# Turning activations with VectorE's 32x32 blocks and a DRAM scratch instead of TensorE

## The edit

Five kinds of data (qa, f, q, gb, and the softmax weights in two halves p0 and p1) are no longer turned by TensorE. VectorE transposes their 32x32 blocks into eg or eg2, which lie unused at that time. GpSimd stores each of the four bands of 32 partitions into a DRAM scratch of 512 KB with a DMA of its own (runs of 1 KB), waits for them, and loads the scratch back with one DMA (4 KB for each partition), in an order that leaves every block in its turned place. ScalarE, VectorE and TensorE then read it from SBUF. There are 24 such round trips. The steps of the users are moved back, the first scores from step 4 to 6, the products with the values from 16 and 28 to 21 and 33, the f steps from 9 and 26 to 14 and 31, and so on; the PSUM banks of the turns and the 16 copies of pT out of PSUM fall away.

```diff
@@ -326,6 +332,24 @@
         out_ready = sem("out_ready")
         out_stored = sem("out_stored")
 
+        TURNED = ("qa", "f", "p0", "q", "gb", "p1")
+        turned_rows = [nc.dram_tensor(f"turned_rows{i}", [P, 4, 256], F32, kind="Internal")
+                       for i in range(NG * len(TURNED))]
+
+        blocks = (eg, eg2)
+
+        def turn_number(kind, j):
+
+            return len(TURNED) * j + TURNED.index(kind)
+
+        def turned_block(tile, m0, nm):
+
+            return tile.rearrange("p b (m c) -> p m b c", c=32)[:, m0:m0 + nm]
+
+        def flat_rows(tile):
+
+            return tile[:].rearrange("p t (b x) -> p (t b) x", b=2)
+
         def count(value, r=0, per=0):
 
...
@@ -495,9 +511,10 @@
         PROJ = [at(TAIL, "proj", 0, c) for c in range(4)]
 
         I_END, OG_END, GA_END = ([at(HEAD, kind, j) + 8 - H0[j] for j in range(NG)] for kind in ("i", "og", "ga"))
-        SCORES, PV1, ATT_END = (4, 16), 28, 31
-
-        F_TURN, Q_TURN, DECAY, KE_TURN = (9, 26), (17, 28), (20, 35), (25, 40)
+        SCORES, VALUES, ATT_END = (6, 18), (21, 33), 36
+
+        F_TURN, Q_TURN, DECAY, KE_TURN = (14, 31), (22, 34), (25, 37), (31, 43)
+        TURN_AT = {"qa": -4, "f": 9, "p0": 12, "q": 17, "gb": 20, "p1": 24}
 
         SS, V, Y, R, NR = 0, 8, 10, 12, 14
...
+        def by_blocks(tile):
+
+            return tile[:].rearrange("p (m b c) -> p m b c", m=4, b=4)
+
+        def by_tile(tile, t):
+
+            return turned_block(flat_rows(tile), 0, 8).rearrange("p (k t) b c -> p t k b c", t=TT)[:, t]
 
         def four(ap):
...
+            def store_turned(kind, j):
+
+                i = turn_number(kind, j)
+                pool.wait_ge(blocks_turned, 2 * (i + 1))
+                rows_ = turned_rows[i].rearrange("(c i) b x -> b i c x", c=4)
+                for b in range(4):
+                    pool.dma_start(rows_[b], flat_rows(blocks[i % 2])[32 * b:32 * b + 32]).then_inc(blocks_stored[i % 2], 16)
+
+            def load_turned(kind, j):
+
+                i = turn_number(kind, j)
+                if kind == "p0" and j:
+                    pool.wait_ge(full(("pv", j - 1, 1)), nth(("pv", j - 1, 1)))
+                if kind == "p1":
+                    pool.wait_ge(full(("pv", j, 0)), nth(("pv", j, 0)))
+                pool.wait_ge(blocks_stored[i % 2], 64 * (i // 2 + 1))
+                to, landed = {"qa": (flat_rows(zb), qaT_landed), "f": (flat_rows(za), fT_landed), "q": (flat_rows(zb), qT_landed),
+                              "gb": (flat_rows(sgb), gbT_landed)}.get(kind, (pT[:].rearrange("p b h k c -> p b (h k c)"),
+                                                                         pT_landed))
+                pool.dma_start(to, turned_rows[i][:]).then_inc(landed, 16)
+
+            for j in range(NG):
+                for kind in TURNED:
+                    store_turned(kind, j)
+                    load_turned(kind, j)
+
 
         @block.tensor
...
-            def weights_turn(j, t, g):
-                name = ("pT", j, t, g)
-                pe.wait_ge(pn_ready, 2 * (2 * j + t) + g + 1)
+            def weighted_values(j, t):
+
+                name = ("pv", j, t)
+                pe.wait_ge(pT_landed, 16 * (2 * j + t + 1))
                 signal, value = bank_free(name)
                 pe.wait_ge(signal, value)
-                for i in range(4):
-                    hh, pair = i // 2, 2 * g + i % 2
-                    mm = pe.transpose(bank(name)[:, i * P:(i + 1) * P], pr[:, pair, hh, 0:P], ident[:])
-                mm.then_inc(full(name), 1)
-
-            def weighted_values(j, t):
-
-                name = ("pv", j, t)
-                pe.wait_ge(pT_out, 2 * (2 * j + t + 1))
-                signal, value = bank_free(name)
-                pe.wait_ge(signal, value)
-                parts_ = ((0, slice(0, P)),) if t == 0 else ((V_MIXED, slice(0, CHUNK)), (V_LATE, slice(CHUNK, P)))
-                for v, qs in parts_:
+                parts_ = ((0, slice(0, 4)),) if t == 0 else ((V_MIXED, slice(0, 2)), (V_LATE, slice(2, 4)))
+                for v, bs in parts_:
                     for hh in range(2):
-                        mm = pe.matmul(four(bank(name)[hh * HD:(hh + 1) * HD, :])[:, :, qs], vv[:, v, j, :],
-                                       pT[:, hh, :, qs], start=True, stop=True, skip_group_check=True)
+                        out_ = bank(name)[hh * HD:(hh + 1) * HD, :].rearrange("p (k b c) -> p k b c", k=4, b=4)
+                        mm = pe.matmul(out_[:, :, bs], vv[:, v, j, :], pT[:, bs, hh].rearrange("p b k c -> p k b c"),
+                                       start=True, stop=True, skip_group_check=True)
                 mm.then_inc(full(name), 1)
 
...
@@ -844,31 +882,12 @@
                         turn(("kT", t), lambda i: gate[:, t, i * P:(i + 1) * P])
                 for j in range(NG):
                     a, h = n - A0[j], n - H0[j]
-                    if a == -3:
-                        for t in range(TT):
-                            pe.wait_ge(qa_rotated, 2 * j + t + 1)
-                            turn(("qaT", j, t), lambda i: zb[:, t, i * P:(i + 1) * P])
                     for t in range(TT):
                         if a == SCORES[t]:
                             scores(j, t)
-                            if t == 1:
-                                weighted_values(j, 0)
-                        for g in range(2):
-                            if a == SCORES[t] + 7 + 2 * g:
-                                weights_turn(j, t, g)
-                    if a == PV1:
-                        weighted_values(j, 1)
-                    if a == ATT_END:
-                        for t in range(TT):
-                            pe.wait_ge(gb_sig, 2 * j + t + 1)
-                            turn(("gbT", j, t), lambda i: sgb[:, t, i * P:(i + 1) * P])
+                        if a == VALUES[t]:
+                            weighted_values(j, t)
                     for hp in range(2):
-                        if h == F_TURN[hp]:
-                            pe.wait_ge(f_out, 2 * (j + 1))
-                            head_turn("fT", j, hp, za)
-                        if h == Q_TURN[hp]:
-                            pe.wait_ge(q_out, 2 * (j + 1))
-                            head_turn("qT", j, hp, zb)
                         if h == KE_TURN[hp]:
 
                             pe.wait_ge(ke_ready, 2 * j + hp + 1)
...
@@ -1078,10 +1097,13 @@
                     a, h = n - A0[j], n - H0[j]
                     if a == -8:
                         z_out("qa", j, za, qa_out)
-                    if a == -2:
-                        for t in range(TT):
-                            act.wait_ge(full(("qaT", j, t)), nth(("qaT", j, t)))
-                            act.activation(qT[:, :, t, :], four(bank(("qaT", j, t))[:]), ACT.Copy)\
+                    if a == 3:
+                        act.wait_ge(qaT_landed, 16 * (j + 1))
+                        if j:
+                            for hh in range(2):
+                                act.wait_ge(full(("score", j - 1, 1, hh)), nth(("score", j - 1, 1, hh)))
+                        for t in range(TT):
+                            act.activation(qT[:, :, t, :].rearrange("p k (b c) -> p k b c", b=4), by_tile(zb, t), ACT.Copy)\
                                .then_inc(qaT_out, 1)
                     if a == 0:
                         if j:
...
+                        act.wait_ge(blocks_stored[0], 64 * 3 * (j + 1))
                         z_out("og", j, eg, og_exp, ACT.Exp, NR)
                     if h == GA_END[j]:
                         act.wait_ge(qa_rotated, 2 * (j + 1))
                         if j:
                             act.wait_ge(gated, 2 * j)
+                        act.wait_ge(blocks_stored[1], 64 * 3 * (j + 1))
                         z_out("ga", j, eg2, ga_exp, ACT.Exp, NR)
                     if h == OG_END[j] + 1:
                         for t in range(TT):
...
-                            act.wait_ge(full(("fT", j, hp)), nth(("fT", j, hp)))
-                            act.activation(hf[:], bank(("fT", j, hp))[:], ACT.Exp, scale=-1.0).then_inc(f_exp, 1)
+                            act.wait_ge(fT_landed, 16 * (j + 1))
+                            act.activation(by_blocks(hf), turned_block(flat_rows(za), 4 * hp, 4), ACT.Exp, scale=-1.0)\
+                               .then_inc(f_exp, 1)
                         if h == F_TURN[hp] + 2:
                             act.wait_ge(f_bounded, i + 1)
                             chain(act.activation(hf[:], hf[:], ACT.Ln, bias=1.0))
...
@@ -1459,6 +1486,25 @@
                 dve.tensor_tensor(ps[:, :, :, 0:P], ps[:, :, :, 0:P], den.unsqueeze(3).to_broadcast([P, 2, 2, P]),
                                   ALU.mult).then_inc(pn_ready, 1)
 
+            def turn_blocks(kind, j):
+
+                i = turn_number(kind, j)
+                if i >= 2:
+                    dve.wait_ge(blocks_stored[i % 2], 64 * (i // 2))
```

(93 more changed lines are left out.)

## The program it belongs to

```python
h = rmsnorm(x, g_mix[i])
z = h @ w_in[i]
q_r, f_r, i_r, og_r, q_a, k_a, v_a, gate_a, gate_b = split_columns(z)
o_a = hgrn2_mixer(q_r, f_r, i_r, og_r, lower_bounds[i], hgrn_norm_g[i])
o_b = swa_sink_attention(q_a, k_a, v_a, sinks[i], cos, sin)
merged = jnp.concatenate([jax.nn.sigmoid(gate_a) * o_a, jax.nn.sigmoid(gate_b) * o_b], axis=-1)
x = x + merged @ w_out[i]
h = rmsnorm(x, g_mlp[i])
x = x + jnp.square(jax.nn.relu(h @ w_up[i])) @ w_down[i]
x = x + jax.nn.sigmoid(x @ w_ple_gate[i]) * (p[i] @ w_ple_proj[i])
return rmsnorm(x, g_final)
```

## Where the time went without the edit

| what | value |
|---|---|
| time, median of three runs | 1712.78 us (1712.71 to 1712.86) |
| profiled execution: its own time, its span | 1712.3 us, 1710.6 us |
| TensorE busy | 1696.8 us, 99% of the span |
| VectorE, ScalarE, GpSimd busy | 64%, 54%, 1% |
| share of TensorE in the chain that ended last | 96% |
| granted clock of TensorE | 0.998 |
| DMA, mean over the span | 184 GB/s; the weight queue's packets fill 59.2% of 16 engines |
| landing of one 512 KB chunk of w_in, median | 3.7 us |
| 200 to 400 us: TensorE, VectorE, ScalarE busy | 200.00, 141.78, 115.15 us |

### Its profile

How to read it: one execution, slowest core, us unless ns; L and a number is a source line. 1 busy time by engine, 2 the same in 40 slices (tenths; PEclk the granted TensorE clock), 3 DMA queues, 4 the chain that set the end, 5 groups by cost and what they waited for, 6 DMA issues and landing times.

```text
span 1710.6 us, 22406 instructions
## 1 busy us (share of the span) xinstructions
PE 1696.8 (99%) x8697; PEld 1419.3 (83%) x8697; DVE 1102.8 (64%) x1405; ACT 924.0 (54%) x1227; POOL 20.1 (1%) x72
## 2 busy tenths in 40 slices
PE   9999999999999999999999999999999999999997
PEld 7887888888888888888888888888888888888886
DVE  6767857875668766687685565656565656566565
ACT  6566656555565555655545544544454545454454
POOL 4000000000000000000000000000000000000000
PEclk9999999999999999999999999999999999999999
DMA  7755565556655566555556565656566666665553
GB/s 229 213 175 173 174 178 166 179 176 179 186 175 177 173 182 186 176 170 174 183 180 208 182 200 179 203 178 203 183 199 185 197 186 196 184 199 188 180 189 131
DMA packets 163293, 315.32 MB, mean 184 GB/s; under 512 B 10161, under 2 KB 10482, under 8 KB 163058
## 3 DMA queue, kind: packets, MB, share of 16 engines
q1 hardware_dynamic: 162016, 312.01, 59.2%
q10 hardware_dynamic: 1170, 1.87, 0.3%
HBM read 311.74 MB, written 2.10 MB: 183 GB/s over the span
## 4 chain that ended last, share of the span: by engine, by line
PE 96%; POOL 1%; DVE 1%; ACT 1%; issue 0%; DMA 0%; ACTq 0%; DVEq 0%
PE acc L679 21%; PE acc L680 21%; PE acc L685 21%; PE acc L695 6%; PE turn L695 6%; PE turn L679 3%; PE turn L685 3%; PE turn L680 3%; PE turn L702 3%; PE acc L702 3%; PE turn L724 2%; PE turn L756 0%; PE turn L780 0%; PE turn L829 0%; PE turn L768 0%
## 5 line engine op out<-in xcount | busy, mean ns | idle before, releaser
L1350 DVE TENSOR_TENSOR w_lo<-w_raw,w_hi 128x1024 fp32r<-128x1024 f32 x588 | 720.0, 1224 | 560.7 <-ACT w_hi L990 557.1
L990 ACT ACTIVATE w_hi<-w_raw 128x1024 fp32r<-128x1024 f32 x588 | 622.5, 1059 | 695.1 <-PE acc L685 438.0
L679 PE MATMUL acc<-w_hi,hT 128*128 128x512 f32 x1104 | 434.8, 394 | 1.1 <-ACT w_hi L990 1.1
L680 PE MATMUL acc<-w_hi,hT 128*128 128x512 f32 x1104 | 430.2, 390 | 0.0
L685 PE MATMUL acc<-w_lo,hT 128*128 128x512 f32 x1104 | 295.4, 389 | 0.0
L679 PEld LDWEIGHTS acc<-w_hi,hT 128*128 128x128 f32 x1104 | 207.3, 188 | 45.4 <-ACT w_hi L990 2.6
L685 PEld LDWEIGHTS acc<-w_lo,hT 128*128 128x128 f32 x1104 | 207.3, 188 | 43.5
L680 PEld LDWEIGHTS acc<-w_hi,hT 128*128 128x128 f32 x1104 | 207.4, 188 | 41.6
L679 PE MATMUL acc<-w_hi,mT_hi 128*128 128x512 f32 x416 | 164.4, 395 | 0.0
L680 PE MATMUL acc<-w_hi,mT_lo 128*128 128x512 f32 x416 | 162.2, 390 | 0.0
L695 PE MATMUL acc<-hT,w_hi 128*128 128x512 f32 x448 | 138.9, 391 | 0.0
(11 more groups left out here) (249 smaller groups left out, 1558.1 us busy)
## 6 DMA issues: line engine op xcount, KB each, us to landing
w_raw<-in_w_in_dram SPq DMA_DIRECT2D x232, 512.0 KB, 3.7
w_raw<-in_w_up_dram SPq DMA_DIRECT2D x128, 512.0 KB, 3.9
w_raw<-in_w_down_dram SPq DMA_DIRECT2D x128, 512.0 KB, 4.4
w_raw<-in_w_out_dram SPq DMA_DIRECT2D x64, 512.0 KB, 3.7
w_raw<-in_w_ple_gate_dram SPq DMA_DIRECT2D x32, 512.0 KB, 3.8
x_sb<-in_x_dram SPq DMA_DIRECT2D x8, 256.0 KB, 7.4
w_raw<-in_w_ple_proj_dram SPq DMA_DIRECT2D x4, 512.0 KB, 4.2
out_dram<-x_sb SPq DMA_DIRECT2D x6, 256.0 KB, 3.1
```

The source lines that it names most:

```text
L679: pe.matmul(a, hi[:, k, t, :], w_hi[:, s, kk, :], start=first and kk == 0, stop=False)
L680: pe.matmul(a, lo[:, k, t, :], w_hi[:, s, kk, :], start=False, stop=False)
L990: act.activation(w_hi[:, n % W_SLOTS], w_raw[:, n % RAW_SLOTS], ACT.Copy)\
L1350: dve.tensor_tensor(w_lo[:, n % W_SLOTS], w_raw[:, n % RAW_SLOTS], w_hi[:, n % W_SLOTS].bitcast(F32), ALU.subtract).then_inc(w_lo_ready, 1)
```

## A guess before measuring

TensorE was taken to bound the kernel from 30 to 860 us, idle for almost nothing. 1712.8 us less 20.9 for the turns, plus half a microsecond for small new waits, gave 1692.5 us, 8 in 10 between 1690.0 and 1701.0.

## On the chip

Change in run time: -1.2%.

The changed kernel takes 1691.91 us (median of 4 runs, 1691.71 to 1692.02); the kernel before, on the same chip, 1712.74 us. The ratio is 0.9878, 95% interval 0.9861 to 0.9896: 20.8 us less.

A forecast was written before the change was run, and what follows sets the result against it.

The forecast's parts named there:

- The turns' time on TensorE is the whole gain: On TensorE, 192 turns of 128x128 at 0.109 us each go, taking 20.9 us off the path that sets the end.
- The round trips cost TensorE nothing: What replaces the turns adds only half a microsecond for small new waits, as long as nothing new makes TensorE wait.
- VectorE has room for the block transposes: 48 block transposes at 0.69 us, 33 us less 11.0 us of pT copies, fit VectorE's 230.7 us of waits.
- Weight loads land later and nobody on the path waits: 24 MiB of scratch traffic beside the weights, loads asked four slots ahead: longer landing expected, no wait of TensorE.
- The length of a round trip and the room for it: For f, VectorE's step 9 to ScalarE's step 15: 10 to 13 us guessed, against six chunks, 17.7 us.
- Late by less than three chunks would still cost little: ScalarE runs three chunks (8.9 us) ahead of TensorE; a round trip late by less was claimed to cost little.
- The other side: Slow GpSimd issues bring twelve round trips (qa, f, q) some 15 us late: 72 us lost, 1764 us; slower: chance 0.07.

## Looking back

### Why the prediction was right, and where it was not

The forecast was 1692.5 us and the measurement 1691.91. The main cause: 192 turns of 0.109 us each left TensorE, which had no idle time to fill, and what replaced them came in time for TensorE. Each point on its own:

- **The turns' time on TensorE is the whole gain: right, and the main cause.** Eight turns in a row held TensorE for 0.87 us, 0.109 us each, and TensorE waited for nobody in this stretch; 192 x 0.109 = 20.9 us were forecast and 20.8 us measured. With 192 identity products put back on TensorE and everything else of the change kept, the kernel took 1712.86 us: all came back. What counted was the distance between starts and not the recorded length of a product of 128 columns (272 ns), which would have promised 52 us.
- **The round trips cost TensorE nothing: right.** With the block transposes, stores and loads all taken out, the kernel took 1691.87 us against 1691.91 with them.
- **VectorE has room for the block transposes: right on the mean.** A transpose of 128x512 was taken at 0.69 us, as a copy, and measured 0.69. VectorE's wait for ScalarE's splits between 30 and 860 us went from 230.7 to 195.0 us: room was used, not exceeded. But the room is uneven. Behind the use of f in the second group VectorE was busy for 31.0 of 32.3 us after the change. The Trainium skill (VectorE: DVE Perf Modes, The three transpose paths) says that VectorE turns 32x32 blocks only and TensorE the full 128x128. This kernel is built on that: VectorE turns the blocks and the DMAs put them in place. This way costs the bottleneck nothing, though it is by far the longer (13.7 us from the first store's issue on, against 1.04 us for eight turns in the records).
- **Weight loads land later and nobody on the path waits: right in the outcome.** The median landing of a chunk of w_out went from 3.7 to 5.4 us and was 3.8 us without the round trips, so the scratch traffic made it. ScalarE's waits for w_in's loads grew from 2.0 to 16.1 us, but they were 14.9 us in the kernel without round trips too, so the scratch traffic is not their cause; what is stays open. TensorE felt none of them.
- **The length of a round trip and the room for it: both too favourable.** From VectorE's two transposes to ScalarE's use it was guessed at 10 to 13 us, and the room at 17.7 us (six chunks of 2.95 us). For f in the second group it took 15.3 us, and the room was 13.5 us: ScalarE waited 1.7 us for it, 1.2 us on the mean of the four f, where by the guess f would have been in time by nearly 5 us or more. The Trainium skill (DMA: Bandwidth & Descriptors, Anatomy of one DMA, SWDGE path) puts a DMA issued by GpSimd at 2.0 us and its bytes at 436 GB/s; an estimate from that is 2.3 us for a store of 128 KB and 3.2 us for a load of 512 KB. Here, beside the stream of weights, the medians from issue to landing were 4.4 us for a store and 6.2 us for the load of f, and the measurement decides.
- **"Late by less than three chunks would still cost little": true for the 1.2 us that f was late, but the reckoning behind it is wrong.** ScalarE and VectorE, which split each chunk of weights for TensorE, run three chunks ahead of it, and this lead was taken to swallow any wait up to its length. Three chunks are 8.2 us (2.72 us each where no other products stand between). With the load of f done twice, f came 9.3 us late on the mean of the four groups, 8.05 us more than before; by that reckoning 1.1 us of each would have reached TensorE, some 4 us in all. The kernel took 1704.85 us, 12.9 us more: 3.2 us a group, and 3.9 us in the execution that was traced. Both splitting engines stood still, and VectorE had its own steps to do while it caught up; it was busy for 31.0 of 32 us there, and TensorE waited for its splits up to 38 us behind f. The forecast came out because the real wait was 1.2 us. How much lateness costs nothing lies between 1.2 and 9.3 us and was not measured.
- **The other side (round trips some 15 us late, 1764 us): the mechanism is real and costs more than was reckoned.** There only the lateness beyond 8.9 us was to be paid. With every load done twice, each 4 to 7 us more, the round trips queued behind each other on GpSimd and the kernel took 1743.47 us, slower than before the change (1712.57 in the same rounds). ScalarE waited 8.9 us for each f and 7.7 us for each q, no more than that lead, and yet 12.9 us a group were lost. Two further costs were in it: TensorE itself waited 13.6 us for the softmax weights, and after stops such as one of 3.45 us its granted clock fell to the lower level (0.50), by estimate some 9 us of the 45 that the traced execution lost.

### What to carry to other kernels

Where one engine is busy without gaps, price what leaves it by the distance between starts in its timeline, and not by recorded lengths; then ask of what replaces it only whether it arrives in time. An indirect way that is ten times as long is free if its users are placed behind its landing, but measure the margin. The lead of the engines ahead is not simply the number of slots times their period: after a longer wait they must catch up, and where one of them is busy nearly all the time (here VectorE, 96%) part of the wait still reaches the bottleneck (here 3 to 4 of 8 us). And round trips that one in-order engine issues are late together once one of them is longer than the distance to the next.

### What the runs showed of the hardware

A 128x128 fp32 turn holds TensorE for 0.109 us when turns and products follow each other, though its record lasts 0.27 us. GpSimd issues a DMA of 128 rows in 0.55 us. Stores issued right behind a load of the same queue landed later: the wait for the softmax weights' stores of the second group was 5.5 us after the change and 8.6 us where a second load of f had been issued right ahead of them. Why they were later (the order in the queue or the shared DMA engines) was not told apart. After TensorE had stood idle for 3.45 us, its granted clock was 0.50 and products of 512 columns started 0.43 us apart instead of 0.23.
